# Chunk products of the RWKV-7 front stage as quarter-array products, one PSUM bank per head

### What is the reference?

```python
def step(state, inp):
    r_t, w_t, k_t, v_t, kk_t, a_t = inp
    sa = jnp.einsum('bhij,bhj->bhi', state, -kk_t)
    state = (state * w_t[:, :, None, :]
             + sa[..., :, None] * (kk_t * a_t)[:, :, None, :]
             + v_t[..., :, None] * k_t[:, :, None, :])
    return state, jnp.einsum('bhij,bhj->bhi', state, r_t)
_, o = lax.scan(step, state0, (tmaj(rh), tmaj(wh), tmaj(kh), tmaj(vh), tmaj(kk), tmaj(ah)))
```

### Which lines change?

A product now takes 64 rows (one head) and 64 columns of the stationary operand, and streams `ar` itself with 128 columns (`alpha` and `rho` of one chunk) where it streamed 256. There are 32 products per pair where there were 16. Bank 4 holds head 0 and bank 5 head 1, four chunks each. PE waits for both banks before a set of four chunks, and signals both at the end of the set. The copies into `ar_b`, its memset and their semaphores are gone. The masking has the same shapes and count.

```diff
             def chunk_products(m, k):
 
-                pe.wait_ge(arb_ready, m + 1)
+                pe.wait_ge(turn_ready, m + 1)
                 for qq in range(2):
+                    for h in range(2):
+                        pe.wait_ge(g_free, m * 4 + 2 * qq + h + 1)
+                        pe.sem_inc(gone_on, 1)
                     for j in range(2):
-                        pe.wait_ge(g_free, m * 4 + 2 * qq + j + 1)
-                        pe.sem_inc(gone_on, 1)
-                        for c in range(4 * qq + 2 * j, 4 * qq + 2 * j + 2):
-                            cb = slice(64 * (c % 2), 64 * (c % 2) + 64)
-                            t = slice(c * CH, (c + 1) * CH)
-                            dst = bank[4 + j][cb, :].rearrange("p (h n a t) -> p h n a t", h=2, n=2, a=2)
-                            for n, left in enumerate((bet, kap)):
-                                mm = nc.tensor.matmul(dst[:, :, n], left[:, k, t], ar_b[:, :, :, t].rearrange("p a h t -> p h a t"),
-                                                      start=True, stop=True)
-                        mm.then_inc(g_full, 1)
+                        for n, left in enumerate((bet, kap)):
+                            for par in range(2):
+                                cb = slice(64 * par, 64 * par + 64)
+                                t = slice((4 * qq + 2 * j + par) * CH, (4 * qq + 2 * j + par + 1) * CH)
+                                for h in range(2):
+                                    hb = slice(64 * h, 64 * h + 64)
+                                    dst = bank[4 + h][cb, j * 256 + n * P:j * 256 + (n + 1) * P].rearrange("p (a t) -> p a t", a=2)
+                                    mm = nc.tensor.matmul(dst, left[hb, k, t], ar[hb, k, :, t], start=True, stop=True)
+                                    if j == 1 and n == 1 and par == 1:
+                                        mm.then_inc(g_full, 1)
...
-            def blocks(m, k):
-
-                act.wait_ge(ar_ready, m + 1)
-
-                act.wait_ge(g_free, m * 4 + 2)
-                for n in range(2):
-                    for h in range(2):
-                        hb = slice(64 * h, 64 * h + 64)
-                        ins = nc.scalar.activation(ar_b[hb, n, h, :], ar[hb, k, n, :], ACT.Copy)
-                ins.then_inc(arb_ready, 1)
...
-            nc.vector.memset(ar_b[:, :, :, :], 0.0).then_inc(arb_zero, 1)
...
-                    dve.sem_inc(ar_ready, 1)
...
                     for f in range(4):
                         dve.wait_ge(g_full, m * 4 + f + 1)
-                        nc.vector.tensor_tensor(mats[:, k, f, :, :], bank[4 + f % 2][:, :].rearrange("p (h n) -> p h n", h=2),
+                        nc.vector.tensor_tensor(mats[:, k, f // 2 * 2:f // 2 * 2 + 2, f % 2, :],
+                                                bank[4 + f % 2][:, :].rearrange("p (c n) -> p c n", c=2),
                                                 mask, ALU.mult).then_inc(mats_ready, 1)
                         dve.wait_ge(mats_ready, m * 4 + f + 1)
                         dve.sem_inc(g_free, 1)
```

More of the change, by code:

```diff
@@ L254, in build @@
     ar = a1("ar", [P, 2, 2, SEQ])
-    ar_b = a1("ar_b", [P, 2, 2, SEQ])
     tok = a1("tok", [P, 2, TT, 4, P])
@@ L268, in build @@
          "mats_ready", "tok_ready", "bv_ready", "chain"))
-    ar_ready, arb_zero, arb_ready = (sem(s) for s in ("ar_ready", "arb_zero", "arb_ready"))
     store = [sem("store0"), sem("store1")]
@@ L455, in evac_turns @@
                 act.sem_inc(act_done, 1)
-            def blocks(m, k):
-                act.wait_ge(ar_ready, m + 1)
-                act.wait_ge(g_free, m * 4 + 2)
-                for n in range(2):
-                    for h in range(2):
-                        hb = slice(64 * h, 64 * h + 64)
-                        ins = nc.scalar.activation(ar_b[hb, n, h, :], ar[hb, k, n, :], ACT.Copy)
-                ins.then_inc(arb_ready, 1)
-            act.wait_ge(arb_zero, 1)
             def front(m, k, m_before=None, k_before=None):
@@ L476, in front @@
                 evac_raw(m, k, 1)
-                if m_before is not None:
-                    blocks(m_before, k_before)
                 evac_raw(m, k, 2)
@@ L492, in _ @@
             norm_root(KD - 1, 1)
-            blocks(KD - 1, 1)
             evac_turns(KD - 1, 1)
```

### What did one profiled run look like?

The page is one execution under the profiler, slowest core; times in us unless marked ns, Lnnn a source line. Parts: engine busy times, 40 slices in busy tenths (PEclk is TensorE's granted clock), DMA queues, the critical chain, the costliest instruction groups (busy, mean ns, idle before and its releaser), DMA issues.

```text
span 2400.2 us, 26158 instructions
## 1 busy us (share of the span) xinstructions
PE 1516.4 (63%) x8919; PEld 732.4 (31%) x8919; DVE 1403.2 (58%) x3023; ACT 678.0 (28%) x1731; POOL 648.8 (27%) x599
## 2 busy tenths in 40 slices
PE   6888867999969746656545565654566563433433
PEld 3343423544755633223312231421223240000000
DVE  2546456981523057765466956556686656666663
ACT  2333430102531213332123324222333312322221
POOL 1110001100200023334243343333434324444442
PEclk9999978999989877778756786865786786555555
DMA  4333228112072589999999999999999999999996
GB/s 132 99 101 113 89 70 215 71 39 67 10 271 83 179 311 419 401 403 418 403 420 403 403 405 402 418 403 404 406 385 419 403 405 419 408 407 420 401 397 279
DMA packets 188448, 713.87 MB, mean 297 GB/s; under 512 B 47926, under 2 KB 90280, under 8 KB 121128
## 3 DMA queue, kind: packets, MB, share of 16 engines
q0 software_dynamic: 77696, 550.01, 57.0%
q1 hardware_dynamic: 110344, 162.04, 19.3%
q10 hardware_dynamic: 288, 0.27, 0.0%
HBM read 680.81 MB, written 31.46 MB: 297 GB/s over the span
## 4 chain that ended last, share of the span: by engine, by line
DMA 42%; PE 13%; DVE 8%; issue 3%; ACT 3%; SPq 1%; POOL 1%; ACTq 0%; DVEq 0%; POOLq 0%
DMA slots<-in_peer_uv,expert 37%; PE bank L1507 4%; DMA wring<-in_w_tail 4%; DVE slots L1926 3%; PE bank L1399 2%; PE bank L1519 1%; PE bank L1374 1%; ACT wdiag L1675 1%; PE bank L1439 1%; DVE tail L1790 1%; POOL slots L1255 1%; DMA pick<-in_peer_sub_keys 1%; PE bank L1484 1%; DMA tail<-solve_dram 0%; ACT gel L1668 0%
## 5 line engine op out<-in xcount | busy, mean ns | idle before, releaser
L1926 DVE CUSTOM_DVE_ANT_0 slots<-slots,xr 128x1024 f32<-128x1024 f32 x512 | 620.8, 1224 | 500.0 <-DMA slots<-in_peer_uv,expert 492.4
L1255 POOL DMA_INDIRECT slots<-in_peer_uv,expert x512 | 578.3, 1129 | 1117.1 <-PE bank L1507 804.2
L1507 PE MATMUL bank<-slots,wdiag 128*32 128x512 f32 x2048 | 402.9, 850 | 482.4 <-ACT wdiag L1675 479.6
L1668 ACT ACTIVATE gel<-dots 128x2 f32<-128x2 f32 x256 | 51.9, 203 | 851.4 <-DVE dots L1926 851.0
L1507 PEld LDWEIGHTS bank<-slots,wdiag 128*32 128x32 f32 x2048 | 52.5, 127 | 703.8 <-ACT wdiag L1675 672.5
L1399 PE MATMUL bank<-tail,wring 128*128 128x128 f32 x1280 | 183.2, 306 | 52.9 <-DMA wring<-in_w_tail 51.1
L1399 PEld LDWEIGHTS bank<-tail,wring 128*128 128x128 f32 x1280 | 171.6, 217 | 105.4 <-issue 53.8
L762 PE MATMUL bank<-xnT,wr 128*128 128x512 f32 x416 | 182.3, 597 | 17.7 <-DMA wr<-in_w_in 17.7
L338 PE MATMUL bank<-xnT,w 128*128 128x512 f32 x384 | 175.7, 616 | 0.0
L1675 ACT ACTIVATE wdiag<-gid,gel 128x32 f32<-128x32 f32 x512 | 136.7, 314 | 24.3
L1519 PE MATMUL bank<-hres,cst 128*32 128x512 f32 x64 | 56.9, 1045 | 128.3 <-ACT hres L1687 128.3
(11 more groups left out here) (290 smaller groups left out, 2098.0 us busy)
## 6 DMA issues: line engine op xcount, KB each, us to landing
wring<-in_w_tail SPq DMA_DIRECT2D x128, 512.0 KB, 9.1
tail<-solve_dram SPq DMA_DIRECT2D x7, 2304.0 KB, 12.2
w<-in_w_in POOLq DMA_DIRECT2D x24, 512.0 KB, 4.9
wr<-in_w_in SPq DMA_DIRECT2D x5, 2048.0 KB, 8.1
solve_dram<-tok SPq DMA_DIRECT2D x32, 256.0 KB, 2.9
xr<-xf_dram SPq DMA_DIRECT2D x64, 128.0 KB, 9.4
slots<-in_peer_uv,expert POOLq DMA_INDIRECT x512, 17.3
solve_dram<-mats SPq DMA_DIRECT2D x16, 384.0 KB, 3.1
```

The source lines that it names most:

```text
L1255: pool.indirect_dma_start(slot(n), None, peer_uv, bass.IndirectOffsetOnAxis(ap=expert[:, at:at + 1], axis=0)).then_inc(row_in[n % NS], 16)
L1507: mm = nc.tensor.matmul(bank[f][32 * c:32 * c + 32, :], wdiag[:, at % 4, k, :], slot(2 * at + k)[:, D + f * 512:D + (f + 1) * 512], start= ...
L1668: nc.scalar.activation(gel[:, at % 4, :], dots[:, at % 4, :], ACT.Gelu).then_inc(gel_done, 1)
L1926: nc.vector.tensor_tensor_reduce(u_row, u_row, xr[:, g % 2, :], 1.0, 0.0, ALU.mult, ALU.add, dots[:, at % 4, k:k + 1]).then_inc(dot_done, 1)
```

### What were the times without the change?

| | us |
|---|---|
| median of 3 runs | 2399.73 (2398.41 to 2401.83) |
| the profiled execution's own time | 2401.81 |
| its span | 2400.2 |
| PE busy | 1516.4 |
| VectorE busy | 1403.2 |
| ScalarE busy | 678.0 |
| GpSimd busy | 648.8 |
| mean granted TensorE clock | 0.776 of full speed |

### What happened to the run time?

The edit hardly moved the run time (+0.22%).

| | before | after |
|---|---|---|
| median of 20 runs, us | 2401.38 (2396.88 to 2407.22) | 2407.33 (2400.43 to 2410.54) |
| span of the profiled execution, us | 2400.2 | 2405.3 |
| mean granted TensorE clock | 0.776 | 0.771 |

The ratio after to before is 1.0022, 95% interval 1.0015 to 1.003. On 2401.4 us that is 5.3 us slower, 3.6 to 7.2; the two medians lie 5.95 us apart, which is inside that interval. (The three runs shown ahead of the prediction had a median of 2399.73.)

The account below looks back on a forecast made before the run. The prediction took the first stage's loop through PE and VectorE as the bound: 3.97 us plus 3.4 us of products makes a 7.4 us stretch, 2.6 us longer, eight times 21 us; it predicted 2419 us, 8 times in 10 between 2406 and 2436.

Parts of the forecast that it names:

- the loop through TensorE and VectorE: First stage: whatever lengthens first chunk product to last masking lengthens each of eight steps; 2.6 us longer, 21 us in all.
- the form of the stretch: First chunk product to last masking after the change: 3.97 us plus the time of 64 records, 7.4 us against 4.77 us.
- ScalarE's copies: First stage: 2.55 us of copies end over 7 us before the first product, so removing them gives nothing back.
- TensorE runs without a break from the bonus sum: First stage: after idling 4.63 us for VectorE ahead of that sum, PE runs without a break until the chunk products.
- the price of a record in the quarter products: Chunk products: 0.053 us a record taken as likeliest, 3.4 us for 64; alternatives 0.027 us or 0.107 us.
- the lower case: Chunk products, all four quarters at once: 0.027 us a record, 1.7 us, +0.9 us a step, +7 us in all, 2407 us.
- PE's extra idle time: Second set of chunk products: PE's idling may also lower its clock there; no size given.
- the second case: Chunk products with all four quarters running at once: +7 us in all, 2407 us; not the case taken as likeliest.

### Why was the prediction right and where it was wrong?

The main cause: the change makes TensorE wait for both banks ahead of each set of four chunks and signal both at its end, so products and VectorE's masking no longer overlap. With these joint waits and signals alone, put on the old products, the kernel took 2421.65 us, 19 us more than before. The fast quarter products give about 14 us of that back, and what is left is the measured 5.3 us. With the quarter products kept and only the wait between the sets removed (the second set in two other banks) it took 2401.65 us against 2402.93 us before.

- Right: the loop through TensorE and VectorE carries the stretch from the first chunk product to the last masking once per pair of heads. In every trace VectorE began the next pair some 0.6 us after its last masking, and the end of the first stage moved with the sum of the stretches.
- Right: the form of the stretch, two sets of products, 0.29 us from the last product to the masking and 1.60 us of masking per set, and 0.17 us for the release. With the old products and the joint waits it gives 7.4 us, and 7.38 us were measured.
- Right, as far as the intervals go: ScalarE's copies, which the change removed, are off the loop. Put back into the changed kernel they left its ratio at 1.0023 (1.0014 to 1.0032) against 1.0022. That TensorE runs without a break from the bonus sum (its first work of a step that waits for VectorE) to the products was not quite right: it idled 0.65 us for ScalarE among the transposes, in both kernels where it was read.
- Wrong: the step that failed is the price of a record in the quarter products (each fp32 product is two records). The prediction took 0.053 us as likeliest, half the columns and no overlap of the two heads' row halves, so 3.4 us for 64 records, 2.6 us more per pair and 21 us in all. The trace shows 0.027 us, 1.7 us for 64 records, a stretch of 5.64 us and 0.87 us more per pair. That is the case which the prediction named at 7 us in all and put second. The row halves do overlap: where one head's records ran alone they stood 0.054 us apart, with the heads alternating 0.027 us. The Trainium skill, TensorEngine Tiling (Array Packing), Tiling Modes, describes the 64x64 configuration as four tiles that can load weights and multiply in parallel; by that statement the lower case was the likelier one, and the trace agrees with its 0.027 us.
- Left out of the sum: some 2 us that came back between the stretches, from the last masking of a pair to the first product of the next. The prediction expected that PE's extra idle time might lower its clock in the second set; this happened in one pair of the first seven (6.13 us instead of 5.64 us). More often the clock fell after the set, in projections that have time to spare ahead of the bonus sum: in one step the granted clock was 0.79 there and 1.00 in the critical part behind it, where the kernel before had 0.97 and then 0.86. That step took 31.63 us between the stretches for 34.63 us. In the trace after, the spans between the stretches add up to 2.2 us less than before, 2.0 us of it behind the bonus sum. Why the low level moved was not shown.

So the direction held and the mechanism of the joint waits too, but the size was forecast at 19 us (2 us below what its sum gives, for no stated reason) and measured at 5.3 us, because one term, the products, was taken at twice what it costs. The measured 2407.33 us lies just inside the stated range. That it matches the second case's 2407 us is in part luck: the stretches cost the 7 us of that case, 2.2 us came back elsewhere, and the kernel before measured 1.65 us more over 20 runs than over the three known ahead.

### What carries over to other kernels?

When products alternate with an evacuation over two banks, keep a bank's wait and signal at that bank's own work. A layout that fills both banks before either is released leaves each set's products and the hand-over behind them with nothing to cover them; here that cost 2.6 us a pair. Halving the producer's time gave back 1.7 us of it and could not pay for it, as the consumer fills most of the stretch. The Trainium skill, TensorEngine Tiling (Array Packing), Performance Considerations, says that packing speeds up TensorE and not the evacuation of PSUM; the trace agrees, with maskings of 0.69 us before and after. And when a range of prices per instruction follows from the rows, the case in which independent parts of the array overlap deserves as much weight as the one in which they don't.

### What did the runs show of the hardware?

- Quarter-array fp32 products of 128 streamed columns, each with its own weight load of 64x64, started 0.027 us apart at full clock when they alternated between row halves as well as column halves, and 0.054 us apart when they stayed in one row half (each row half had its own bank). Half-array products (128 rows, 64 columns) of 256 streamed columns started 0.107 us apart. These are the distances of the profile's records, two for each fp32 product.
- Products issued head after head into different row halves did not wait for each other: the second head's began 0.50 us after the first's, while six of the first's 16 records were still to start.
- A low granted clock cost time only where the chain ran through TensorE. In the same step it was 0.97 before and 0.79 after from the last masking to the bonus sum, and that took 12.9 us both times, as VectorE's chain sets it. From the bonus sum to the first product it was 0.86 before and 1.00 after, and that took 21.76 us and 18.77 us.
